# Chain 2 of a hybrid block: when its loads start, how its rows are turned, where its vector products run

## The chip, the core and the metric

The kernel runs on one core of a Trainium2 chip. The metric is the time of one execution on the device in microseconds (us). A core has TensorE (PE: matmuls and transposes into PSUM; PEld is its weight load), VectorE (DVE), ScalarE (ACT), GpSimd (POOL) and SyncE (SP), which run apart and meet at semaphores. Data moves by DMA; here SP, ACT and POOL issue the transfers.

## The reference, cut to what matters

Two layers work on 256 context rows and 512 latent rows of width 1024. Layer 0 has a convolution and pooling mixer and then a mixture of experts (MoE); layer 1 has an mLSTM mixer and another MoE. The change lies between the MoE of layer 0 and the first product of the mixer of layer 1:

```python
for l in range(DEPTH):
    mod_lat = jnp.split((sc @ w_ada[l] + b_ada[l])[:, None, :], 6, axis=-1)
    mod_ctx = jnp.split((scc @ w_ada[l] + b_ada[l])[None, None, :], 6, axis=-1)
    h_lat = modulate(rmsnorm(x_lat, g_mix[l]), mod_lat[0], mod_lat[1])
    ...
        y = moe(jnp.concatenate([h_ctx, h_lat], axis=0), w_router, b_router, w1[l], w3[l], w2[l])
        x_ctx = x_ctx + mod_ctx[5] * y[:n_ctx]
        x_lat = x_lat + mod_lat[5] * y[n_ctx:]
    # layer 1: rmsnorm and modulate again, then mixer_c starts with
    u = h @ w_in          # 768 rows, 1024 -> 4096
```

So each row takes the outputs of its two experts, weighted and gated, is normed over its 1024 elements, modulated by a scale and a shift that are themselves products with w_ada, and goes into the product with w_in_c.

## The kernel before, in words

It is written by hand, one program for each engine, in the order in which the engine is to work; semaphores carry every dependence. There are 768 rows in 6 tiles of 128.

**Experts.** The MoE runs 19 blocks of 128 rows. POOL fetches a block's rows (xg, 512 KB, L911) and writes its result to buf_d (512 KB, L916). After the last fetch, POOL gathers each row's earlier expert output (y1, six gathers of 512 KB, L913); the later one (y0, L928) needs the last block's write, so `gather(2)` waits for moe["done"], a signal that ACT gives when that write has landed.

**Chain 2.** DVE first adds the six y1 tiles to x (`choice(1)`, L2155 and L2156), then for each tile adds y0 (`add`, the same two lines; x_new) and, once ACT has squared and summed the row and taken the root (`norm`: ss, rt), the reciprocal (rs, L2167). ACT scales the row by rs into one of two buffers h (`scaled`; h_rdy). PE transposes h in eight 128 by 128 pieces into PSUM banks 4 and 5 (`to_channels`, L1059), and ACT copies them to hTx (`turned`; ht_rdy). ACT's order is norm(t), scaled(t), turned(t-1).

**Vector products.** The modulation vectors are products of a two-column stationary with pieces of w_ada. An item is 1 MB of w_ada, and `mods(n)` multiplies item n. Items 16 to 19, 20 to 23 and 24 to 27 make one vector each; `vector_out` w = 4, 5, 6 copies them out of PSUM. SP loads items 16 to 23 behind the last uses of expert weights, items 24 to 27 after the first x_new, and craw (2 MB of w_in_c) after the third. PE runs mods 16 to 23 ahead of the first tile and 24 to 27 ahead of the last; after the third tile it transposes vectors 4 and 5 (a_mm, L1469), from which DVE makes mA and mB.

**The mixer's start.** ACT copies the first 128 columns of craw to cw0h, DVE makes the rest, cw0l. Then for eight groups k of channels hTx is modulated to hTy (alternately DVE L2546 and ACT) and split into hTh (ACT) and hTl (DVE, L2555). PE's loop over 16 column tiles ct takes three products (hTh, hTl and the two halves of the weight) for each k; only ct = 0 waits for hTl group by group. The loop goes on to z, 16 tiles more.

A source line of 970 or 1616 is that of a helper (every matmul, every activation); line 1059 is the transpose in `to_channels`.

Of the kernel before, what the change touches and what calls it, by code (L numbers as in the profile page):

```python
# [30 lines left out]
P = 128  # L31
# [102 lines left out]
def program(nc, x, c, ctx_in, c_ctx, w_ada, b_ada, g_mix, g_ffn, g_final, w_in_ab, w_dw_a, b_dw_a, ln_g_a, ln_b_a,  # L134
# [15 lines left out]
    with es:  # L150
# [126 lines left out]
        def chain_arrays(n):  # L277
# [5 lines left out]
            if n == 4:  # L283
# [6 lines left out]
                        h=[at(12288 + D * i, D) for i in range(2)],  # L290
# [148 lines left out]
        def _(sp):  # L439
# [60 lines left out]
            def chain(n):  # L500

                tiles = tiles_of(n)
                for i, (t, j) in enumerate(tiles):
# [230 lines left out]
        def _(pool):  # L734
# [161 lines left out]
            def experts(l):  # L896
# [14 lines left out]
                pool.dma_start(xg, buf_v[:, bass.ds(nb + 1, 1), :].rearrange("p a d -> p (a d)")).then_inc(m["xg"], 16)  # L911
# [4 lines left out]
                pool.dma_start(buf_v[:, bass.ds(nb, 1), :].rearrange("p a d -> p (a d)"), yy).then_inc(m["yst"], 16)  # L916

            def gather(n):

                if n == 2:  # L920
                    pool.wait_ge(moe["done"], 1)
                else:
                    pool.wait_ge(un["copied"], NX * PAIRS)
# [44 lines left out]
        def _(pe):  # L968
# [82 lines left out]
            def to_channels(n, t, j):  # L1051

                src = hall[:, t, :] if n in (1, 3) else CH[n]["h"][j % 2]
                pe.wait_ge(h_rdy, j + 1)
                if j:
                    pe.wait_ge(ht_rdy, j)
                for k in range(KD):
                    part = pairs(src)[:, k // 2, k % 2, :] if n in (1, 3) else src[:, k * P:(k + 1) * P]
                    ins = pe.transpose(ps[:, 4 + k // 4, (k % 4) * P:(k % 4 + 1) * P], part, ident)  # L1059
# [413 lines left out]
            for ct in range(KE):  # L1473
                cols = slice(ct % 4 * P, ct % 4 * P + P)
                pe.wait_ge(c_low, ct + 1)
                if ct >= 4:
# [9 lines left out]
                ins.then_inc(xm_mm, 1)  # L1486
            for z in range(16):
# [126 lines left out]
        def _(act):  # L1614
# [22 lines left out]
            def norm(n, t, j):  # L1637

                s = j % 2
                dst = hall[:, t, :] if n in (1, 3) else CH[n]["h"][j % 4 if n == 4 else s] if n else sqs[s]  # L1640
# [6 lines left out]
                if n == 2 and j - 2 >= tiles_of(n)[0][1]:  # L1647
                    act.wait_ge(tr_rdy, j - 1)
# [6 lines left out]
            def turned(n, t, j):  # L1655
# [7 lines left out]
                go(dst, psf[:, 4 * 512:6 * 512].rearrange("p (k n) -> p k n", n=P), ACT.Copy).then_inc(ht_rdy, 1)  # L1663

            def scaled(n, t, j):

                act.wait_ge(rs_rdy, t + 1)
                go(CH[n]["h"][j % 2], CH[n]["xt"][x_place(n, j)], ACT.Copy, scale=rs[:, j % 2:j % 2 + 1]).then_inc(h_rdy, 1)

            def chain(n):  # L1670
# [3 lines left out]
                for t, j in tl:  # L1674
# [111 lines left out]
            def experts(l):  # L1786
# [62 lines left out]
                go(ss[:, 0:1], ones[:, 0:1], ACT.Copy).then_inc(m["done"], 1)  # L1849

# [98 lines left out]
            await_stores(act, 3)  # L1949
# [3 lines left out]
            for k in range(KD):  # L1953
# [9 lines left out]
                n += 1  # L1963
            for ct in range(1, 4):
                high_slice(ct)
            vector_store(6)
# [96 lines left out]
        def _(v):  # L2063
# [58 lines left out]
            def chain(nn):  # L2122
# [35 lines left out]
                def normed(t, j):  # L2158
# [373 lines left out]

            v.wait_ge(a_mm, 3)
# [344 lines left out]
```

## Time and profile before

| | |
|---|---|
| three runs, median (lowest to highest) | 2461.29 us (2457.35 to 2463.47) |
| the profiled execution, its time and its span | 2461.31 us, 2459.7 us |
| PE, DVE, ACT, POOL busy, share of the span | 94%, 66%, 38%, 17% |
| chain that ended last, by engine | PE 81%, DMA 9%, DVE 4%, ACT 2%, issue 2%, POOL 1% |
| granted clock of TensorE, mean | 0.971 |

PE busy counts overlapping matmuls, so 94% doesn't mean that PE is at its peak. In the 40 slices of the page PE falls below 9 tenths in the first, in the last and in the slice around 1260 us, where the experts have ended and the mixer of layer 1 has not begun: this is the stretch of the change. All times within the execution below are us from the start of the span.

### The profile page before, as it was taken

What the parts mean: (1) busy time and instruction counts of PE and PEld (TensorE: products, weight loads), DVE (VectorE), ACT (ScalarE), POOL (GpSimd) and SP (SyncE); (2) the same over time, 40 slices, a digit from 0 to 9 for tenths busy, and PEclk for the clock granted to TensorE, in tenths of its full rate; (3) what the DMA queues carried; (4) which work ended last, traced back from release to release, by engine and by line L of the source; (5) the groups of instructions that cost most, each with busy time, mean ns of one, the idle gap of its engine ahead of it and who ended that gap; (6) DMA issues with size and microseconds to landing.
All of it is one profiled execution on the core that took longest, in us unless ns stands there. A gap on an engine that the chain in (4) does not pass through costs nothing.

```text
span 2459.7 us, 42712 instructions
## 1 busy us (share of the span) xinstructions
PE 2321.2 (94%) x16387; PEld 1553.2 (63%) x16388; DVE 1625.6 (66%) x2005; ACT 946.8 (38%) x1167; POOL 427.6 (17%) x461
## 2 busy tenths in 40 slices
PE   6999989999999999999969999999999899999984
PEld 3555534457888888888847887666644455555542
DVE  2899985447898889888976651677534633454544
ACT  3000014115777777777754232466421111111111
POOL 0633431220000000000020000211000223233323
PEclk8999989999999999999989999999999899999997
DMA  9111075539999999999992132212543979999997
GB/s 342 58 44 59 34 293 167 182 113 402 421 401 388 380 395 383 385 389 392 378 380 81 62 124 104 87 54 75 193 154 140 412 313 376 404 421 420 420 420 309
DMA packets 154320, 649.12 MB, mean 264 GB/s; under 512 B 27866, under 2 KB 42874, under 8 KB 99458
## 3 DMA queue, kind: packets, MB, share of 16 engines
q1 hardware_dynamic: 126624, 577.40, 59.7%
q0 software_dynamic: 16192, 57.53, 6.5%
q10 hardware_dynamic: 11426, 13.12, 1.5%
q8 instruction: 52, 0.85, 0.1%
q14 instruction: 26, 0.21, 0.0%
HBM read 595.13 MB, written 52.86 MB: 263 GB/s over the span
## 4 chain that ended last, share of the span: by engine, by line
PE 81%; DMA 9%; DVE 4%; ACT 2%; issue 2%; POOL 1%; SPq 0%; ACTq 0%; DVEq 0%; POOLq 0%
PE ps L970 78%; DMA arena<-in_w_dram 6%; DMA chunk<-in_w_ada_dram 1%; ACT arena L1616 1%; DVE arena L2380 1%; PE ps L1212 1%; PE ps L1190 1%; PE ps L1196 1%; DMA arena<-h_d,uix 1%; PE ps L1059 1%; POOL arena L769 0%; DMA buf_d<-arena 0%; PE ps L1586 0%; DMA arena<-in_w_ada_dram 0%; DMA arena<-buf_d,slots 0%
## 5 line engine op out<-in xcount | busy, mean ns | idle before, releaser
L970 PE MATMUL ps<-arena 128*32 128x256 f32 (+5 forms) x10296 | 1188.7, 407 | 38.9 <-DVE arena L2380 12.3
L970 PEld LDWEIGHTS ps<-arena 128*32 128x32 f32 (+1 forms) x10296 | 652.5, 129 | 521.1 <-issue 318.5
L2433 DVE TENSOR_TENSOR wl<-wx,wh 128x2048 fp32r<-128x2048 f32 x228 | 511.1, 2285 | 18.5 <-ACT wh L1616 18.5
L1616 ACT ACTIVATE arena<-ps 128x256 f32<-128x256 f32 (+5 forms) x389 | 176.4, 478 | 864.0 <-PE ps L970 616.9
L1616 ACT ACTIVATE wh<-wx 128x2048 fp32r<-128x2048 f32 x228 | 432.4, 1915 | 80.8 <-PE ps L970 75.9
L2380 DVE COPY arena<-arena 128x2048 f32<-128x2048 f32 x180 | 222.7, 1297 | 273.1 <-PE ps L970 228.8
L970 PE MATMUL ps<-wh,xT 128*128 128x512 f32 x1184 | 379.2, 394 | 1.2 <-issue 0.7
L970 PEld LDWEIGHTS ps<-wh,xT 128*128 128x128 f32 x1184 | 222.5, 188 | 53.1 <-issue 1.2
L2502 DVE SCALAR_TENSOR_TENSOR arena<-arena,par 128x768 f32<-128x768 f32 x232 | 241.1, 1112 | 0.0
L970 PE MATMUL ps<-wl,xT 128*128 128x512 f32 x608 | 239.4, 394 | 0.0
L970 PE MATMUL ps<-wh,gT 128*128 128x512 f32 x608 | 199.5, 399 | 0.0
L1616 ACT ACTIVATE arena<-arena 128x1024 f32<-128x1024 f32 (+3 forms) x53 | 50.0, 947 | 271.0 <-DVE arena L2141 147.6
L970 PEld LDWEIGHTS ps<-wh,gT 128*128 128x128 f32 x608 | 114.4, 188 | 24.9
L970 PEld LDWEIGHTS ps<-wl,xT 128*128 128x128 f32 x608 | 114.2, 188 | 24.8
L970 PE MATMUL ps<-wl,gT 128*128 128x512 f32 x304 | 119.4, 393 | 0.0
L907 POOL DMA_DIRECT2D buf_d<-arena x18 | 9.7, 538 | 600.2 <-ACT arena L1616 600.2
L805 POOL TENSOR_TENSOR arena<-cst,arena 128x128 f32<-128x128 f32 x96 | 45.4, 513 | 297.4 <-PE ps L970 230.7
L1616 ACT ACT_TABLE_LOAD x66 | 84.7, 1283 | 23.6 <-PE ps L970 18.6
L2521 DVE TENSOR_TENSOR cwl<-craw,cwh 128x512 fp32r<-128x512 f32 (+1 forms) x47 | 38.5, 858 | 82.0 <-ACT cwh L1616 81.9
L970 PE MATMUL ps<-hTh,cwh 128*128 128x512 f32 x240 | 81.3, 339 | 0.0
L970 PE MATMUL ps<-hTh,cwl 128*128 128x512 f32 x240 | 80.6, 336 | 0.0
L970 PE MATMUL ps<-hTl,cwh 128*128 128x512 f32 x240 | 80.6, 336 | 0.0
(362 smaller groups left out, 2267.1 us busy)
## 6 DMA issues: line engine op xcount, KB each, us to landing
wx<-in_w_dram SPq DMA_DIRECT2D x228, 1024.0 KB, 8.4
arena<-in_w_dram SPq DMA_DIRECT2D x192, 1024.0 KB, 21.8
arena<-in_w_ada_dram SPq DMA_DIRECT2D x40, 1024.0 KB, 8.6
craw<-in_w_in_c_dram SPq DMA_DIRECT2D x8, 2048.0 KB, 8.7
buf_d<-arena POOLq DMA_DIRECT2D x1, 14848.0 KB, 57.5
arena<-buf_d POOLq DMA_DIRECT2D x19, 512.0 KB, 10.0
buf_d<-arena POOLq DMA_DIRECT2D x19, 512.0 KB, 7.7
arena<-in_w_in_ab_dram SPq DMA_DIRECT2D x8, 1024.0 KB, 12.6
```

Source lines behind the costliest of these rows:

```text
L805: return pool.tensor_tensor(dst.rearrange("p (g o) -> p g o", o=4), bc(cst[:, C_G4:C_G4 + 32], 2, 4), bc(raw[:, m, t], 1, 32), ALU.mult)
L907: pool.dma_start(buf_v[:, bass.ds(b, 1), :].rearrange("p a d -> p (a d)"), yy).then_inc(m["yst"], 16)
L970: return pe.matmul(bank_ap, lhsT, rhs, start=first, stop=last)
L1059: ins = pe.transpose(ps[:, 4 + k // 4, (k % 4) * P:(k % 4 + 1) * P], part, ident)
L1190: ins = pe.transpose(ps[:, 4 + k // 4, (k % 4) * P:(k % 4 + 1) * P], pairs(xg)[:, k // 2, k % 2, :], ident)
L1196: ins = pe.transpose(ps[:, q, k * P:(k + 1) * P], pairs(gg)[:, 2 * q + k // 2, k % 2, :], ident)
L1212: ins = pe.transpose(ps[:, bank, i * P:(i + 1) * P], src.rearrange("t (p i) -> t i p", i=2)[:, i, :], ident)
L1616: return act.activation(out_, in_, f, **kw)
L2380: v.tensor_copy(un_w[g], un_raw[g]).then_inc(un["copied"], 1)
L2433: v.tensor_tensor(wl[:, g], wx[:, g], whs[g % NH].bitcast(F32), ALU.subtract).then_inc(m["low"], 1)
L2502: ins = v.scalar_tensor_tensor(acc[k % 2], src, w, acc[k % 2], ALU.mult, ALU.add)
L2521: v.tensor_tensor(cwl[what], craw[what], cwh[what].bitcast(F32), ALU.subtract).then_inc(c_low, 1)
```

## The change

- The last fetch of expert rows, whose data nobody uses, shrinks from 128 rows to one.
- POOL itself waits for the last block's write and gathers y0; it no longer waits for ACT's signal.
- SP loads items 16 to 19 as before. Items 20 to 23 and the first craw follow the third y0 gather's landing; items 24 to 27 follow the last x_new.
- `scaled` is gone: DVE multiplies the identity by rs (128 by 128, `turn`, two buffers), and PE multiplies the row tile by that diagonal with an ordinary matmul instead of a transpose. Scale and turn become one step. Odd tiles use banks 0 and 1, even ones 4 and 5.
- PE runs mods 20 to 23 behind the third tile (t = 2) and mods 24 to 27 in the mixer, behind ct = 0. The transposes of vectors 4 and 5 come after the last tile. `vector_out(5)` follows ACT's loop; `vector_out(6)`, now from bank 7, follows the high slices 1 to 3; ct = 3 waits for it.
- DVE makes cw0l ahead of mA and mB; ACT waits for the stores of chain 2 after the split and not before it.

```diff
-            for n in range(16, 24):
+            for n in range(16, 20):
                 sp.wait_ge(moe["used"], nb * PAIRS + (n - 16 + 4))
                 item_load(n)
+            sp.wait_ge(y_in[2], y_gathered(2, 2))
+            for n in range(20, 24):
+                item_load(n)
+            sp.dma_start(craw, wc[:, :, 0:512]).then_inc(cw, 16)
...
-                    if n == 2 and i == 0:
-                        sp.wait_ge(x_new, j + 1 - NT)
+                    if n == 2 and i == len(tiles) - 1:
                         sp.wait_ge(u_mm, 21)
                         for k in range(24, 28):
                             item_load(k)
-                    if n == 2 and i == 2:
-                        sp.dma_start(craw, wc[:, :, 0:512]).then_inc(cw, 16)
...
-                pool.dma_start(xg, buf_v[:, bass.ds(nb + 1, 1), :].rearrange("p a d -> p (a d)")).then_inc(m["xg"], 16)
+                pool.dma_start(xg[0:1, :], buf_v[0:1, bass.ds(nb + 1, 1), :].rearrange("p a d -> p (a d)")).then_inc(m["xg"], 16)
...
                 pool.dma_start(buf_v[:, bass.ds(nb, 1), :].rearrange("p a d -> p (a d)"), yy).then_inc(m["yst"], 16)
+                pool.wait_ge(m["yst"], nb * 16 + 16)
+                pool.sem_inc(pool_s, 1)
             def gather(n):
-                if n == 2:
-                    pool.wait_ge(moe["done"], 1)
...
-                src = hall[:, t, :] if n in (1, 3) else CH[n]["h"][j % 2]
+                src = hall[:, t, :] if n in (1, 3) else CH[n]["xt"][x_place(n, j)]
                 pe.wait_ge(h_rdy, j + 1)
-                if j:
+                if n == 2 and t == 1:
+                    pe.wait_ge(u_ev, 5)
+                elif n == 2:
+                    pe.wait_ge(ht_rdy, j - 1)
+                else:
                     pe.wait_ge(ht_rdy, j)
+                b0 = 0 if n == 2 and t % 2 else 4
...
+                        ins = mm(to, src[:, k * P:(k + 1) * P], CH[n]["turn"][j % 2], True, True)
...
-            for n in range(16, 24):
+            for n in range(16, 20):
                 mods(n)
             for t, j in tiles_of(2):
                 to_channels(2, t, j)
-                if t == 4:
-                    for n in range(24, 28):
+                if t == 2:
+                    for n in range(20, 24):
                         mods(n)
-                if t == 2:
+                if t == NT - 1:
                     pe.wait_ge(u_ev, 6)
...
+                if ct == 3:
+                    pe.wait_ge(u_ev, 7)
...
                 ins.then_inc(xm_mm, 1)
+                if ct == 0:
+                    for n in range(24, 28):
+                        mods(n)
...
-                    if n == 2:
-                        scaled(n, t, j)
                     if n == 2 and t:
                         turned(n, t - 1, j - 1)
-                    if n == 2 and t == 0:
-                        vector_out(5)
                 if n == 2:
+                    vector_out(5)
                     act.wait_ge(cw, 16)
                     go(cw0h, craw[:, :, 0:P], ACT.Copy).then_inc(c_high, 1)
-                    vector_out(6)
                     turned(n, t, j)
...
                     if nn == 2:
                         v.reciprocal(rs[:, s:s + 1], rt[:, s:s + 1]).then_inc(rs_rdy, 1)
+                        if j - 2 >= tl[0][1]:
+                            v.wait_ge(tr_rdy, j - 1)
+                        v.wait_ge(rs_rdy, t + 1)
+                        v.tensor_scalar(ch["turn"][s], ident, rs[:, s:s + 1], None, ALU.mult).then_inc(h_rdy, 1)
```

## Rows read from the trace of the kernel before

**Rows 1.** The chain that ended last, 1252 to 1440: start, us, engine and line.
```profile
1252.35 1.03 ACT arena L1616
1254.05 7.32 DMA buf_d<-arena
1261.87 6.51 DMA arena<-buf_d,slots
1292.01 4.65 PE ps L970 x72
1296.65 1.04 PE ps L1059 x8
1312.28 127.10 PE ps L970 x726
```
**Rows 2.** Timeline of DVE: start, us, line, operation, tiles, [idle before, releaser].
```profile
1245.90 2.28 DVE L2433 TENSOR_TENSOR wl<-wx,wh 128x2048 fp32r<-128x2048 f32 x1
1251.62 1.28 DVE L2155 SCALAR_TENSOR_TENSOR arena<-arena,wsel 128x1024 f32<-128x1024 f32 x1 [3.44 <-issue]
...
1265.84 1.22 DVE L2156 TENSOR_TENSOR arena<-arena 128x1024 f32<-128x1024 f32 x1
1268.50 1.28 DVE L2155 SCALAR_TENSOR_TENSOR arena<-arena,wsel 128x1024 f32<-128x1024 f32 x1 [1.44 <-DMA arena<-buf_d,slots]
...
1298.86 1.65 DVE L2546 TENSOR_SCALAR hTy<-hTx,mA,mB 128x256 f32<-128x256 f32 x4 [0.61 <-ACT hTx L1616]
```
**Rows 3.** Timeline of POOL and SP: xg, third y0 gather, items 24 to 27.
```profile
1228.10 0.54 POOL L911 DMA_DIRECT2D arena<-buf_d  x1 [8.77 <-PE ps L970]
...
1264.38 0.94 POOL L928 DMA_INDIRECT arena<-buf_d,slots  x1 [0.30 <-issue]
...
1271.10 2.84 SPq L467 DMA_DIRECT2D arena<-in_w_ada_dram  x4
```
**Rows 4.** Timeline of ACT: a tile's norm, scaled and turned; then cw0h.
```profile
1278.65 1.05 ACT L1616 ACTIVATE arena<-arena 128x1024 f32<-128x1024 f32 x1
...
1279.82 0.30 ACT L1616 ACTIVATE rt<-ss,epsc 128x1 f32<-128x1 f32 x1
1280.42 1.15 ACT L1616 ACTIVATE arena<-arena,rs 128x1024 f32<-128x1024 f32 x1 [0.30 <-DVE rs L2167]
1281.47 1.00 ACT L1616 ACTIVATE hTx<-ps 128x1024 f32<-128x1024 f32 x1
...
1295.94 1.06 ACT L1616 ACTIVATE cw0h<-craw 128x1024 fp32r<-128x1024 f32 x1 [2.29 <-DMA craw<-in_w_in_c_dram]
```
**Rows 5.** DMA issues, us to landing last: xg (1228), item 27 (1273).
```profile
arena<-buf_d POOLq DMA_DIRECT2D x1, 512.0 KB, 7.6
...
arena<-in_w_ada_dram SPq DMA_DIRECT2D x1, 1024.0 KB, 16.8
```
**Rows 6.** DMA issues, little traffic beside: gathers at 2432, 2435; output stores.
```profile
arena<-buf_d,u_slots POOLq DMA_INDIRECT x1, 4.3
...
arena<-buf_d,u_slots POOLq DMA_INDIRECT x1, 5.7
...
out_dram<-arena SPq DMA_DIRECT2D x4, 512.0 KB, 2.6
```
**Rows 7.** Timeline of PE: mods 20 to 23; 24 f32 products; one mods.
```profile
1267.78 1.03 PE L970 MATMUL ps<-arena,scT 128*2 128x256 f32 x8 [6.26 <-DMA arena<-in_w_ada_dram]
...
1269.44 4.88 PE L970 MATMUL ps<-arena,scT 128*2 128x256 f32 x56
...
1563.33 5.62 PE L970 MATMUL ps<-arena 128*128 128x128 f32 x48
1568.88 1.05 PE L970 MATMUL ps<-arena,scT 128*2 128x256 f32 x16
```
**Rows 8.** Stretches of 1 us: busy (count), granted clock, DMA share, GB/s.
```profile
1269.00:1270.00 1.00, 1.00 (x16) 0.43 (x12) 0.96 (x2) 0.00 (x0) 1.00 (x1) 0.50 0.13 53
...
1278.00:1279.00 1.00, 0.10 (x1) 0.14 (x2) 1.00 (x1) 1.00 (x2) 0.00 (x0) 1.00 1.02 418
```

More of the change, by code:

```diff
@@ L289, in chain_arrays @@
                         tmp=at(43120, D), htt=at(44144, KD, P),
-                        h=[at(12288 + D * i, D) for i in range(2)],
+                        h=[at(12288, D)], turn=[at(13312 + P * i, P) for i in range(2)],
                         y=[[at(o + D * i, D) for i in range(NT)] for o in (44144, 6144)])
@@ L916, in experts @@
                 pool.dma_start(buf_v[:, bass.ds(nb, 1), :].rearrange("p a d -> p (a d)"), yy).then_inc(m["yst"], 16)
+                pool.wait_ge(m["yst"], nb * 16 + 16)
+                pool.sem_inc(pool_s, 1)
             def gather(n):
-                if n == 2:
-                    pool.wait_ge(moe["done"], 1)
-                else:
+                if n == 4:
                     pool.wait_ge(un["copied"], NX * PAIRS)
@@ L1051, in to_channels @@
             def to_channels(n, t, j):
-                src = hall[:, t, :] if n in (1, 3) else CH[n]["h"][j % 2]
+                src = hall[:, t, :] if n in (1, 3) else CH[n]["xt"][x_place(n, j)]
                 pe.wait_ge(h_rdy, j + 1)
-                if j:
+                if n == 2 and t == 1:
[3 more added lines that the diff above has]
+                else:
                     pe.wait_ge(ht_rdy, j)
+                b0 = 0 if n == 2 and t % 2 else 4
                 for k in range(KD):
-                    part = pairs(src)[:, k // 2, k % 2, :] if n in (1, 3) else src[:, k * P:(k + 1) * P]
-                    ins = pe.transpose(ps[:, 4 + k // 4, (k % 4) * P:(k % 4 + 1) * P], part, ident)
+                    to = ps[:, b0 + k // 4, (k % 4) * P:(k % 4 + 1) * P]
+                    if n in (1, 3):
+                        ins = pe.transpose(to, pairs(src)[:, k // 2, k % 2, :], ident)
+                    else:
+                        ins = mm(to, src[:, k * P:(k + 1) * P], CH[n]["turn"][j % 2], True, True)
                 ins.then_inc(tr_rdy, 1)
@@ L1639, in norm @@
                 s = j % 2
-                dst = hall[:, t, :] if n in (1, 3) else CH[n]["h"][j % 4 if n == 4 else s] if n else sqs[s]
+                dst = hall[:, t, :] if n in (1, 3) else CH[n]["h"][j % 4 if n == 4 else 0] if n else sqs[s]
                 src = CH[n]["xt"][x_place(n, j)] if n else x0[:, t, :]
@@ L1645, in norm @@
                     act.wait_ge(x_new, j + 1 - NT)
-                if n == 2 and j - 2 >= tiles_of(n)[0][1]:
-                    act.wait_ge(tr_rdy, j - 1)
                 if j >= 2:
@@ L1662, in turned @@
                     dst = (hTx if n == 2 else hT)[:, :, t * P:(t + 1) * P]
[L1663 to L1668, printed above, removed]
+                b0 = 0 if n == 2 and t % 2 else 4
+                go(dst, psf[:, b0 * 512:(b0 + 2) * 512].rearrange("p (k n) -> p k n", n=P), ACT.Copy).then_inc(ht_rdy, 1)
             def chain(n):
@@ L1849, in experts @@
                 go(ss[:, 0:1], ones[:, 0:1], ACT.Copy).then_inc(m["done"], 1)
+                act.wait_ge(m["done"], 1)
             for i in range(3):
@@ L1948, in _ @@
             act.wait_ge(h_rdy, 3 * NT)
-            await_stores(act, 3)
             act.wait_ge(a_mm, 3)
@@ L1963, in _ @@
                 n += 1
+            await_stores(act, 3)
             for ct in range(1, 4):
                 high_slice(ct)
+            vector_out(6)
             vector_store(6)
@@ L2531, in low_chunk @@
                 low(KE + KD * g + k, (slice(None), k, slice(None)))
+            low_slice(0)
             v.wait_ge(a_mm, 3)
@@ L2539, in _ @@
             v.tensor_copy(mB[:].rearrange("p (c h) v -> p c h v", h=2), turned[:, 0, :, :, 0:2]).then_inc(md_v, 1)
-            low_slice(0)
             v.wait_ge(md_v, 8)
@@ L2806 @@
 LN_COLS = (slice(0, S_CTX), slice(S_CTX, S))
-VBANK = (0, 1, 2, 3, 0, 2, 0, 6, 0, 2)
+VBANK = (0, 1, 2, 3, 0, 2, 7, 6, 0, 2)
 ST_OF = [0, 1, 0, 1, None, None, 0, 1, 0, 1]
```

## The prediction

> **What bounds the kernel now.** The page first: PE is below 9 tenths only at both ends and around 1260 us. The chain of waits says why [rows 1]: ACT copies the last block's result at 1252.35, and from 1312.28 on PE alone carries the chain for 127 us. Between lie 60 us in which DMA, DVE, ACT and PE take turns, and only these can shrink. Anything that adds PE work after 1312 is paid in full. The reader is to see four pieces in the 60 us.
>
> First the last block's write (issued 1254.05, 7.3 us) and the first y0 gather (issued 1261.87, 6.5 us) [rows 1]. Both are slow because SP's loads run beside them: with little beside them gathers land in 4.3 and 5.7 us and a store of 512 KB in 2.6 us [rows 6]. Second DVE: it starts the y1 sums at 1251.62, ends them at 1267.06 and waits 1.44 us for y0 until 1268.50 [rows 2]; so the DMA path is only 1.4 us later than DVE's own. Third six tiles at ACT's pace: Square, root, scaled, turned, 3.8 us from 1278.65 to 1282.47 [rows 4]. Fourth the end: mods 24 to 27 hold PE for 4.65 us ahead of the last tile [rows 1], craw lands only when cw0h starts at 1295.94 [rows 4], and DVE begins to modulate at 1298.86 [rows 2]. From there to 1312.28 it is 13.4 us of splitting, which the change leaves alone.
>
> I make the sum against the profiled execution, 2461.31 us with a span of 2459.7; the median of the runs is 2461.29, so nothing has to be shifted. Runs spread by about 3 us to either side; 0.3% (7.4 us) is about what a measurement can tell from no change.
>
> **Part 1: y1 and the smaller fetch.** xg lands at 1235.7 (1228.10 + 7.6) [rows 3, 5], the six gathers behind it by 1251.62, when DVE starts [rows 2]: 2.65 us for each 512 KB of POOL's queue. Without xg the gathers end one place earlier, at 1249.0; DVE is free at 1248.18 [rows 2]. The six sums take 15.4 us as before and end at 1264.4. If nothing comes of it they end at 1267.1; the earliest is 1263.6.
>
> **Part 2: write and gather.** SP now has only items 16 to 19 out, which were landing when the write began. The write costs between 2.6 [rows 6] and 7.3; I take 3.3, the 2.6 plus POOL's own issue, because little is left beside it. POOL's own wait in place of ACT's signal saves some 0.2 us. First gather issued 1257.65, landed 1262: before DVE is ready. So DVE decides, and the first `add` starts at 1264.4, not at 1268.50: **4.1 us earlier**. The third gather is issued 2.5 us after the first (1264.38 against 1261.87 [rows 1, 3]) and takes 5.7: 1265.9. Its bounds are 1263.7 (2.6 and 4.3) and 1270.9 (today's 7.3 and 6.5).
>
> **Part 3: the tiles.** `scaled` (1.15 us [rows 4]) leaves ACT. DVE gets a product of 128 by 128: no row has it; 128 by 256 takes 0.41 [rows 2], so at most that; I take 0.3. DVE then needs 2.57 (sums) + 0.5 = 3.1 us for a tile, ACT 2.5. PE's eight transposes took 1.04 us [rows 1]; the eight products are f32. 24 of this size are 48 instructions in 5.62 us [rows 7]: two passes, 0.234 us each, so 2.0 us for a tile at full clock, and some 3.6 at half (passes doubled). With two pairs of banks this fits DVE's pace. Tile 2 leaves PE at about 1279. The last x_new is at 1264.4 + 2.5 + 5 x 3.1 = 1282.4.
>
> The page "TensorE: Matmul & The Clock Gate" of the Trainium skill (Terms) says that transpose mode is four times faster for FP32 than an ordinary matmul, which speaks against this exchange. By that a tile would cost 3.9 us; it is the fourth rival below. The rows show a factor of two.
>
> **Part 4: mods 20 to 23 behind tile 2.** This decides. They were done by 1274.3 in a time when PE had nothing else; now PE waits for them with tiles 3 to 5 queued behind. Their loads start when the third gather has landed, 1265.9. The nearest row is the four items 24 to 27: issued from 1271.10 [rows 3], the last lands at 1273.5 + 16.8 = 1290.3 [rows 5], 19.2 us. One gather and one store of x (512 KB, 1.25 us each at 418 GB/s) fewer run beside them now: 16.6, so **1282.5**. The floor is 4 MB at 418 GB/s [rows 8] and some 2 us to land: 12. The four mods cost 4.3 at full clock (1.05 each and the bias), and 6.5 from 1267.78 to 1274.32 [rows 7], where PE had stood and the granted clock was 0.50, its 1.2 GHz level [rows 8]. At 1278, with PE idle, it was still 1.00 [rows 8]. PE stands for about 3 us here, so either may come: I take 5.0. PE goes on at 1287.5, tile 3 ends at 1289.5.
>
> What is late next is ACT's order: norm(5) stands behind turned(3), which waits for tile 3. So turned(3) 1.05, norm(5) 1.5, reciprocal and diagonal 0.6, tile 5 2.05, turned(5) 1.05 [durations from rows 4 and above], and 0.4 because DVE now makes cw0l first and mA, mB behind the vectors' transposes: 6.7 us in a row. DVE modulates from **1296.2**, against 1298.86: 2.7 us gained of the 4.1.
>
> **Part 5: mods 24 to 27 in the mixer.** Their 4.65 us leave the gap (that is in the walk above) and come back as 4.3 behind ct = 0, where PE is the bound: +4.3 in full. If ct = 1 had idle time they would be free; the chain shows none.
>
> **At nothing.** Craw now follows item 23 by some 5.6 us, as it did item 27: 1288, and ACT wants it at 1292; 4 us of cover. Items 24 to 27 start at about 1284 behind craw and the stores, some 8 MB at 418 GB/s: 1304, wanted at 1311; if that cover goes, PE stands after ct = 0. SP's new wait has only these loads and the x stores behind it; POOL's new wait only the gathers; DVE's wait for PE ahead of diagonal 5 only cw0l; ACT's wait for the stores comes, by this walk, some 8 us after the last one lands; ct = 3 waits for a copy that is done two column tiles earlier.
>
> **Sum:** 2461.3 - 2.7 + 4.3 = **2462.9 us**.
>
> **Rivals.** (1) The loads come early. Third gather at 1263.7 and 12 us for the items: mods follow tile 2 at 1279.2, at full clock end at 1283.5, and modulating starts at 1292.2. Shift -6.7, with part 5 -2.4: 2458.9. For it: DMA ran at 418 GB/s at 1278 [rows 8]; against it: items 24 to 27 took 19 us. 25%.
> (2) Slower: the loads come late, because what thins out is only SP's part. With today's 7.3 and 6.5 the third gather lands at 1270.9, 19.2 us put the items at 1290.1, the mods take 6.5, and modulating starts at 1305.3: +6.4 + 4.3, 2472. It is slower by 0.3% from an arrival of the items at 1288.3 on. For it: four items that were loaded under the write now lie behind it. 12%.
> (3) The mixer hides mods 24 to 27, for instance because the split for ct = 1 was late anyway: 2458.6. Against it stands the unbroken chain from 1312.28. 6%.
> (4) An f32 product costs four passes of 0.117 us: 3.9 us for a tile, twice on the path: +3.8, 2466.7. Against it: the count of 48. 3%.
> (5) More is gained than the rows show, both (1) and (3) and a faster split with the clock up, which no row bounds: 2453 or less. 6%.
> My own case keeps 48%, with 2460 to 2466.
>
> **Numbers.** Cases (1), (3), (4) and mine lie within 0.3% of today: 82%. Slower 12%, faster 6%. The range of 8 in 10 reaches below (1) by the spread of the runs and into (2): 2456.5 to 2470.
>
> **What will show it.** Right: the first `add` at 1264 to 1265; the third gather at 1266 and mods 20 at 1281 to 1284 after a wait of PE for the load; norm(5) after turned(3); modulating at 1295 to 1297; 72 small products behind ct = 0, and the chain PE alone from there. Wrong: y1 ending at 1251.6 as before; mods 20 right behind tile 2 (case 1) or after 1288 (case 2); a tile of 3.9 us on PE at full clock; PE idle behind ct = 0, for items 24 to 27 or for the split.

## The result and the profile after

The changed kernel takes 2468.04 us (median of 8 runs, 2465.98 to 2471.32), the kernel before 2460.96 us (2457.35 to 2463.47): a ratio of 1.0032 with an interval of 1.0023 to 1.0042. It is slower by some 7 us, where 2462.9 was forecast; the time lies inside the forecast range, near its upper end. Measured once more beside other kernels (e8 below) it was 2466.71 against 2460.80, 1.0019 (1.0010 to 1.0028). So the loss is between 2.5 and 10 us, most likely 5 to 7.

The profiled execution has a span of 2468.4 us and a time of 2470.18. Two profiles differ already ahead of the changed stretch: the last product of the experts ends at 1252.23 in the kernel before, 0.12 us ahead of ACT's copy [rows 1], and at 1253.05 after. In the text below "at E + 16.3" means 16.3 us behind that end, and only such times are compared. The last product in both, and the first product of ct = 1 in the kernel before:

```profile
1251.83 0.40 PE L970 MATMUL ps<-wh,gT 128*128 128x512 f32 x1
...
1313.49 0.50 PE L970 MATMUL ps<-hTh,cwh 128*128 128x512 f32 x1
```

```profile
1252.65 0.40 PE L971 MATMUL ps<-wh,gT 128*128 128x512 f32 x1
```

The chain of waits of the changed kernel, from the last expert product to the mixer (start, length, what); it answers to [rows 1]:

```profile
1253.17 1.03 ACT arena L1630
...
1254.88 2.98 DMA buf_d<-arena
...
1257.90 1.14 issue
...
1261.56 5.49 DMA arena<-buf_d,slots
...
1268.62 16.31 DMA arena<-in_w_ada_dram
...
1284.98 7.75 PE ps L971 x88
...
1304.02 26.02 PE ps L971 x180
```

The write that took 7.32 us takes 2.98, as SP's loads are out of its way (with the loads early again, in e1 below, it takes 8.4). In place of DVE's sums and ACT's tiles the chain now holds a load: items 20 to 23, which SP issues when the third gather has landed. It holds the path for 17.9 us, from 1267.06 to 1284.94. From 1304.02 PE alone carries the chain, from within ct = 0 on, where before it did so from 1312.28 [rows 1]. PE's own rows show the wait and what follows (start, length, shape and count, idle time ahead and what ended it):

```profile
1272.28 5.55 PE L971 MATMUL ps<-arena 128*128 128x128 f32 x32 [14.14 <-DVE arena L2177]
1279.18 2.05 PE L971 MATMUL ps<-arena 128*128 128x128 f32 x16 [1.35 <-DVE arena L2177]
1284.98 0.61 PE L971 MATMUL ps<-arena,scT 128*2 128x256 f32 x8 [3.75 <-DMA arena<-in_w_ada_dram]
...
1285.84 4.89 PE L971 MATMUL ps<-arena,scT 128*2 128x256 f32 x56
1290.66 3.84 PE L971 MATMUL ps<-arena 128*128 128x128 f32 x32
1295.85 2.05 PE L971 MATMUL ps<-arena 128*128 128x128 f32 x16 [1.35 <-DVE arena L2177]
...
1302.03 0.47 PE L971 MATMUL ps<-hTh,cw0h 128*128 128x512 f32 x1 [3.69 <-DVE hTl L2565]
...
1314.25 0.61 PE L971 MATMUL ps<-arena,scT 128*2 128x256 f32 x8
...
1315.11 3.21 PE L971 MATMUL ps<-arena,scT 128*2 128x256 f32 x56
1318.24 0.50 PE L971 MATMUL ps<-hTh,cwh 128*128 128x512 f32 x1
```

Behind tile 2 PE stands 3.75 us for the load; mods 20 to 23 then take 5.68 us, and tiles 3 and 4 follow. Behind ct = 0 stand mods 24 to 27: 1314.25 to 1318.24, 3.99 us, with no wait for their load, and ct = 1 follows at once. ACT and DVE show who queued behind tile 3 (the same columns):

```profile
1292.75 1.02 ACT L1630 ACTIVATE hTx<-ps 128x1024 f32<-128x1024 f32 x1 [9.10 <-PE ps L971]
```

```profile
1266.83 1.28 DVE L2161 SCALAR_TENSOR_TENSOR arena<-arena,wsel 128x1024 f32<-128x1024 f32 x1
...
1271.94 0.29 DVE L2177 TENSOR_SCALAR arena<-cst,rs 128x128 f32<-128x128 f32 x1
...
1295.24 0.16 DVE L2173 RECIPROCAL rs<-rt 128x1 f32<-128x1 f32 x1 [10.27 <-ACT rt L1630]
...
1299.07 1.65 DVE L2556 TENSOR_SCALAR hTy<-hTx,mA,mB 128x256 f32<-128x256 f32 x4 [0.31 <-ACT hTx L1630]
```

ACT waits 9.10 us for tile 3 and only then makes the Square of norm(5), at 1293.67, and DVE's reciprocal for it starts at 1295.24. The first sum of y0 is at E + 13.8 (E + 16.3 before, [rows 2]), modulating starts at E + 46.0 (46.6 before) and ct = 1 at E + 65.2 (61.3 before). So of the 2.5 us that the DMA path and DVE gained, 0.6 arrive at the split, and 3.9 us are lost by ct = 1.

All kernels of this study in these terms, each from one profile; the last columns come from the timed runs, against the runs of the kernel before beside them (e2 and e9 leave out products of vector 6, so only their profiles up to there are used):

| kernel | first y0 sum | modulating | ct = 1 | median less before's | ratio (95%) |
|---|---|---|---|---|---|
| before | E + 16.3 | 46.6 | 61.3 | | |
| changed | 13.8 | 46.0 | 65.2 | +7.1 | 1.0032 (1.0023 to 1.0042) |
| changed, again | 13.8 | 45.4 | 64.0 | +5.9 | 1.0019 (1.0010 to 1.0028) |
| e1 loads early | 17.1 | 43.8 | 62.5 | +2.6 | 1.0008 (0.9999 to 1.0017) |
| e2 a quarter of vector 6 | 13.7 | 45.5 | 64.1 | | |
| e9 half of vector 6 | 13.9 | 47.1 | 64.4 | | |
| e3 before, products added | 16.1 | 46.8 | 65.5 | +3.5 | 1.0016 (1.0007 to 1.0025) |
| e12 before, small fetch | 15.4 | 46.0 | 60.7 | +1.3 | 1.0004 (0.9995 to 1.0013) |
| e6 before, diagonal | 15.7 | 44.6 | 59.1 | -1.3 | 0.9998 (0.9989 to 1.0007) |
| e7 before, place | 16.1 | 45.3 | 60.6 | -3.2 | 0.9986 (0.9977 to 0.9995) |
| e4 early and split | 17.0 | 39.8 | 58.0 | -3.5 | 0.9985 (0.9976 to 0.9994) |
| e5 craw first | 19.9 | 44.8 | 59.4 | +0.7 | 0.9996 (0.9986 to 1.0006) |
| e10 between products | 16.9 | 39.6 | 58.8 | -0.5 | 0.9998 (0.9989 to 1.0007) |
| e11 craw second | 15.9 | 39.9 | 54.5 | -2.6 | 0.9989 (0.9980 to 0.9998) |

One profile and a median of some ten runs agree here to about 5 us (furthest apart in e5, profiled at 2456.40 with a median of 2461.47). Mechanisms are read below from the profiles, gains and losses from the timed runs.

### The profile page after: what moved, and what is told of

The parts are those of the page before. It is cut to its first block, busy times and chain, and to the rows that moved or that the text cites. A ratio compares the mean times of both kernels' runs of the same rounds, so it can differ in the third digit from the quotient of the medians.

```text
span 2468.4 us, 42812 instructions
## 1 busy us (share of the span) xinstructions
PE 2329.9 (94%) x16435; PEld 1562.2 (63%) x16436; DVE 1628.5 (66%) x2011; ACT 940.6 (38%) x1161; POOL 428.4 (17%) x461
## 4 chain that ended last, share of the span: by engine, by line
PE 84%; DMA 8%; DVE 4%; issue 2%; ACT 1%; POOL 1%; SPq 1%; ACTq 0%; DVEq 0%; POOLq 0%
PE ps L971 80%; DMA arena<-in_w_dram 4%; DMA arena<-in_w_in_ab_dram 1%; PE ps L1221 1%; DMA arena<-in_w_ada_dram 1%; ACT arena L1630 1%; PE ps L1199 1%; PE ps L1205 1%; DVE arena L2390 1%; PE ps L1066 0%; POOL arena L770 0%; SPq L447 0%; PE ps L1600 0%; DMA arena<-h_d,uix 0%; DVE arena L2160 0%
## 5 line engine op out<-in xcount | busy, mean ns | idle before, releaser
L971 PE MATMUL ps<-arena 128*32 128x256 f32 (+4 forms) x10392 | 1210.3, 408 | 52.5 <-DVE arena L2177 16.8
L971 PEld LDWEIGHTS ps<-arena 128*32 128x32 f32 (+1 forms) x10392 | 668.9, 131 | 540.3 <-issue 321.2
L806 POOL TENSOR_TENSOR arena<-cst,arena 128x128 f32<-128x128 f32 x96 | 45.4, 514 | 284.3 <-PE ps L971 216.9
## 6 DMA issues: line engine op xcount, KB each, us to landing
arena<-buf_d POOLq DMA_DIRECT2D x18, 512.0 KB, 10.2
```

The costliest lines, as they stand in the source:

```text
L806: return pool.tensor_tensor(dst.rearrange("p (g o) -> p g o", o=4), bc(cst[:, C_G4:C_G4 + 32], 2, 4), bc(raw[:, m, t], 1, 32), ALU.mult)
L971: return pe.matmul(bank_ap, lhsT, rhs, start=first, stop=last)
```

## The experiments

The theory after this profile: the changed kernel loses because mods 24 to 27 are paid in full in the mixer, while the late loads of items 20 to 23 eat what the DMA path gained. Rivals: the late loads are worth it; the products are hidden; a shift at ct = 1 grows later, because the whole lost more than 3.9. "The split" below is the work of ACT and DVE from modulating to the last hTl; chain 3 is the norm ahead of the second MoE, and the units are the work of that MoE.

### e1: the loads early again

```diff
-            for n in range(16, 20):
+            for n in range(16, 24):
                 sp.wait_ge(moe["used"], nb * PAIRS + (n - 16 + 4))
                 item_load(n)
             sp.wait_ge(y_in[2], y_gathered(2, 2))
-            for n in range(20, 24):
-                item_load(n)
             sp.dma_start(craw, wc[:, :, 0:512]).then_inc(cw, 16)
```

> The changed kernel with one part undone: items 16 to 23 are again loaded together as the last weights come free; craw still follows the third gather, and the vector products stay where the change put them. Theory (the late loads make PE stand 3.75 us behind tile 2, and norm(5) queues behind that): the write costs some 7 us again and the first sum of y0 starts at about 1268.5 instead of 1266.8, but mods 20 to 23 follow tile 2 without a wait at about 1281 and end at 1286, DVE modulates at about 1295 instead of 1299: some 4 us less than the changed kernel, 2464. Rival (the write and the gathers are worth more than PE's wait): modulating at 1299 or later, 2468 or more.

PE in this kernel; mods 20 to 23 start at 1283.93:

```profile
1281.95 2.05 PE L969 MATMUL ps<-arena 128*128 128x128 f32 x16 [0.49 <-DVE arena L2175]
1283.93 0.61 PE L969 MATMUL ps<-arena,scT 128*2 128x256 f32 x8
...
1284.79 3.21 PE L969 MATMUL ps<-arena,scT 128*2 128x256 f32 x56
1287.93 3.84 PE L969 MATMUL ps<-arena 128*128 128x128 f32 x32
```

The write takes 8.4 us again and the first sum is 3.3 us later than in the changed kernel, yet modulating is 2.2 us earlier and ct = 1 2.7 us earlier; the whole is 2463.83, as the theory had it. (By the ratios in the table that is clear of the first measurement of the changed kernel; the interval of the second overlaps.) Mods 20 to 23 follow tile 2 without a wait and take 4.0 us where they took 5.7. So the late loads give 3.3 us to DVE's sums and take 5.5 back on the way to modulating; at ct = 1 they cost 2.7 us against the first profile of the changed kernel, and 1.5 against the second.

### e2 and e9: what the moved products cost

```diff
+                cs = range(1) if w == 6 else range(4)
                 for i in range(2):
-                    for c in range(4):
+                    for c in cs:
...
```

> The changed kernel, with three quarters of the products of mods 24 to 27 left out (three of the four column groups of vector 6, so that vector is not computed there). It leaves 18 of 72 passes. Theory (PE is the bound behind ct = 0, the products are paid in full): the group shrinks from 4.0 to about 1.0 us, ct = 1 starts 3.0 us earlier, the whole falls by 3.0 to about 2465. Rival 1 (a shift here grows in the later stages, which would explain that the whole lost 7 us where this place lost 4): 5 us or more, 2463 or less. Rival 2 (the products hide behind the split for ct = 1): no change, 2468.

PE behind ct = 0:

```profile
1310.69 0.59 PE L971 MATMUL ps<-arena,scT 128*2 128x256 f32 x2
1311.12 0.59 PE L971 MATMUL ps<-bada,cst 128*2 128x256 f32 x2
1311.55 3.19 PE L971 MATMUL ps<-arena,scT 128*2 128x256 f32 x14
1314.67 0.50 PE L971 MATMUL ps<-hTh,cwh 128*128 128x512 f32 x1
```

Eighteen passes take 1310.69 to 1314.67, 3.98 us, as long as 72. The theory's 1.0 us is refuted, but not the theory: the edit took away no time at all. The four column groups, which write to four different groups of rows of the bank, run side by side, and the price is that of the 18 steps. e9 takes steps away instead:

```diff
-                for i in range(2):
+                for i in range(1 if w == 6 else 2):
                     for c in range(4):
...
```

> The changed kernel with half of the contraction of vector 6 left out (of each of mods 24 to 27 the products of the first 128 rows stay, those of the second go), so vector 6 is only half summed; it goes into the norm of the second layer ahead of the router, so from the units on the times are not comparable. The run with one column group instead of four kept its group at 4.0 us with 18 of the 72 passes: the four column groups run side by side, and the price is that of the 18 steps. Theory: 10 steps stay, the group takes 10 x 0.22 = 2.2 us, ct = 1 starts 1.8 us earlier than in the two looks at the changed kernel (63.98 and 65.19 behind the last expert product), at 62.2 to 63.4: paid in full. Rival (the group's time is hidden, or set by something else than its steps): the group at 4 us, or ct = 1 still at 64 to 65.

```profile
1316.12 0.61 PE L971 MATMUL ps<-arena,scT 128*2 128x256 f32 x8
1316.56 0.61 PE L971 MATMUL ps<-bada,cst 128*2 128x256 f32 x8
1316.99 1.48 PE L971 MATMUL ps<-arena,scT 128*2 128x256 f32 x24
1318.39 0.50 PE L971 MATMUL ps<-hTh,cwh 128*128 128x512 f32 x1
```

With 10 steps the group takes 2.27 us, and ct = 1 follows at once: paid in full, 0.22 us a step. That ct = 1 was to come at E + 62.2 to 63.4 failed (64.4), because modulating came at E + 47.1: mods 20 to 23 took 6.5 us here, 1286.16 to 1292.66, at the lower clock from their start. From modulating to ct = 1 it is 17.3 us, where the two profiles of the changed kernel have 19.2 and 18.6. (The whole takes 2497.52 us in e2 and 2477.76 in e9; from the units on these are not comparable.)

### e3: the same products added to the kernel before

```diff
                 ins.then_inc(xm_mm, 1)
+                if ct == 0:
+                    ...  # 32 products ps[32 * c:, 7] += scT x hTh[:, 2 * j + i, 0:256], 4 biases
```

> The kernel before, with 72 passes of the shape of mods 24 to 27 (products of the transposed vectors with 256 columns of hTh, and their biases) added behind ct = 0 into a bank that is free there. Theory (paid in full, and a shift stays as large as it is): ct = 1 starts 4.0 us later, the whole is 2461 + 4 = 2465. Rival 1 (a shift of 4 us grows later): 2468. Rival 2 (hidden): 2461.

```profile
1312.41 0.61 PE L970 MATMUL ps<-hTh,scT 128*2 128x256 f32 x8
...
1313.28 3.21 PE L970 MATMUL ps<-hTh,scT 128*2 128x256 f32 x56
1316.41 0.50 PE L970 MATMUL ps<-hTh,cwh 128*128 128x512 f32 x1
```

4.00 us at this place, ct = 1 at E + 65.5 against 61.3, and 4.4 us at the end of the span; the whole is 2464.68 against 2461.23. Paid in full, not hidden, and a shift here does not grow on its way. With e9 that refutes the second rival, and by itself the third: from ct = 1 to the 48 products of chain 3 shown below it is 574.9 to 575.4 us in this kernel, the one before and both profiles of the changed one.

### e7 and e6: the place alone, the diagonal alone

```diff
                 to_channels(2, t, j)
-                if t == 4:
+                if t == NT - 1:
                     for n in range(24, 28):
                         mods(n)
...
```

> The kernel before with one thing moved: mods 24 to 27 run behind the last tile, in the time in which DVE and ACT split, instead of ahead of it (vector 6 goes to bank 7 and is taken out behind the split). Loads, transposes and scaled are those of the kernel before. Theory (the place of the products decides): tile 5 is free 4.65 us earlier, at 38.8 behind the last expert product; what is late next is craw, which landed only at 43.7, so cw0h holds turned(5) and modulating starts at about 45.5 instead of 46.6: 1 us gained, 2460. If craw had been waited for by chance only, modulating starts at 42 and the whole is 2457. Rival (PE in the split is not free: the products delay the first product of ct = 0): ct = 1 later than 61.3, 2461 or more.

e6 has the diagonal turn and the two pairs of banks of the changed kernel, with its late copy of vector 6 from bank 7, its order of cw0l ahead of mA and mB, and its later wait of ACT for the stores; loads, fetch, POOL's wait and the place of all mods are as before.

> The kernel before with the diagonal turn and the two pairs of banks alone: loads, fetch, waits of POOL, mods 16 to 23 ahead of the tiles and mods 24 to 27 ahead of the last tile as in the kernel before (vector 6 in bank 7 and taken out late, as the changed kernel has it). Theory (a tile takes 2.9 us instead of 3.8, but mods 24 to 27 stand ahead of the last tile and their items land 38 us behind the last expert product, craw at 43.7): tile 4 ends 4 us earlier, mods 24 to 27 wait for their load and end at 42.5 instead of 43.4, DVE modulates at 45.5 instead of 46.6; the whole within 1.5 us of the kernel before, 2460. Rival (the turn was what set the end of the stage): modulating at 43 or earlier, 2457 or less.

The longest piece in the chain of each, first of e7, then of e6:

```profile
1273.88 19.04 DMA craw<-in_w_in_c_dram
```

```profile
1275.39 17.95 DMA craw<-in_w_in_c_dram
```

Modulating at E + 45.3 and E + 44.6, where 45.5 was expected of both. Each removes what held the end of the stage, and each meets craw, which both kernels issue behind the third sum of y0 and behind four items: the chain names it for 18 to 19 us, up to ACT's copy to cw0h. The place alone makes the kernel faster by 0.14% (0.05 to 0.23): 3.2 us in the median, more than the 1 us that was expected and the 0.7 us at ct = 1. The diagonal alone makes no difference that the runs show.

### e4: both, with the loads early

Against the changed kernel, cut; the loads of items 20 to 23 are early as in e1, and items 24 to 27 are loaded behind the first sum.

```diff
-            for n in range(16, 20):
+            for n in range(16, 24):
                 mods(n)
             for t, j in tiles_of(2):
                 to_channels(2, t, j)
-                if t == 2:
-                    for n in range(20, 24):
-                        mods(n)
                 ...
+            for n in range(24, 28):
+                mods(n)
             for ct in range(KE):
```

> The diagonal turn, the pairs of banks, the small fetch and POOL's wait of the changed kernel, but items 16 to 23 loaded together and mods 16 to 23 ahead of the tiles as in the kernel before, items 24 to 27 loaded behind the first store of x, and mods 24 to 27 behind the turned vectors, in the time in which DVE and ACT split the first tile and PE has nothing to do. Theory (what the change lost are the late loads and the place of the products): tiles at 2.9 us each from a first sum at 1268.5, norm(5) without a wait behind turned(3), DVE modulates at about 1291.5, mods 24 to 27 end ahead of the first product of ct = 0 at 1295, ct = 1 starts at 1306.5 against 1313.5 in the kernel before: 2454. Rival (with all loads early, the gathers and craw come late again, or items 24 to 27 land behind 1295): modulating at 1296 or later, 2459 to 2464.

PE at the end of the stage:

```profile
1291.03 2.05 PE L970 MATMUL ps<-arena 128*128 128x128 f32 x16 [0.22 <-DVE arena L2173]
1292.92 0.60 PE L1474 MATMUL ps<-cst,arena 128*128 128x128 f32 x4
1298.42 0.87 PE L970 MATMUL ps<-arena,scT 128*2 128x256 f32 x8 [4.90 <-DMA arena<-in_w_ada_dram]
```

Modulating at E + 39.8, 6.8 us ahead of the kernel before: the tiles follow each other every 2.9 us, the last 2.3 us behind its neighbour, and craw, which comes behind the third gather, is there. But items 24 to 27 land only at 1298.37, E + 43.9, so PE stands 4.90 us and the first product of ct = 0 waits for the mods until 1304.10, where the split alone would have let it start at 1297.2. Expected were 2454, measured 2457.70 against 2461.23. The rival's wait was there, though not its time of modulating. Still this version beats both kernels, and it is 6.1 us shorter than e1, measured beside it.

### e5, e10 and e11: what holds e4

These edits are shown against e4, and cut: e5 and e11 no longer load items 24 to 27 behind the first sum, and e5 gives POOL's wait back to ACT's signal. e5:

```diff
-            sp.wait_ge(y_in[2], y_gathered(2, 2))
-            sp.dma_start(craw, wc[:, :, 0:512]).then_inc(cw, 16)
...
             sp.wait_ge(moe["done"], 1)
+            sp.dma_start(craw, wc[:, :, 0:512]).then_inc(cw, 16)
+            sp.wait_ge(y_in[0], y_gathered(2, 0))
+            sp.wait_ge(u_mm, 21)
+            for n in range(24, 28):
+                item_load(n)
...
```

> The kernel with early loads and the products in the split, with three changes more: craw is loaded as soon as the last block's write has landed (the trace shows the DMA engines at 70 to 370 GB/s from 1266 to 1280 there, against 410 before), items 24 to 27 behind the first y0 gather instead of the first sum, and POOL waits again for ACT's signal instead of doing its own wait. Counted from the last product of the experts, that kernel modulated at 39.8 us, had items 24 to 27 at 43.9, and began ct = 1 at 58.0. Theory (there the items hold PE, and with it the first product of ct = 0, 6.8 us past the split): items at 36, mods 24 to 27 done by 43, ct = 0 from 42.8, bound by the split as in the kernel before (14.7 us from modulating to its end): ct = 1 at 54.5, the whole 3.5 us less, 2454. Rival (craw and the items take the DMA engines from the gathers of y0, the sums wait): modulating at 42 or later, ct = 1 at 57 or later, 2457 or more.

Its chain of waits, the first and the fourth gather of y0:

```profile
1259.78 9.02 DMA arena<-buf_d,slots
...
1269.06 10.19 DMA arena<-buf_d,slots
```

The rival came true. A gather of some 5 us takes 9 to 10 beside craw (2 MB) or the items (4 MB) on SP's queue, the first sum starts at E + 19.9, and modulating at E + 44.8. The whole is 2461.47, no faster than the kernel before. e10:

```diff
-            for n in range(24, 28):
-                mods(n)
...
+                    if ct == 0 and k % 2 == 0:
+                        mods(24 + k // 2)
```

> The kernel with early loads and the products in the split (modulating at 39.8 behind the last expert product, items 24 to 27 at 43.9, ct = 1 at 58.0), with mods 24 to 27 put between the products of ct = 0: one behind the products of k = 0, 2, 4 and 6 each. There PE stands for the split between two k (0.7 us of 1.4 at full clock). Theory: ct = 0 starts at 42.8, the first mods wait 1 us for their item, the rest fits between; PE has 8.4 + 4.0 us of work in 11.7 us of split, so ct = 1 starts at 55.5 to 56: 2 us less, 2455.5. Rival (the granted clock is at its lower level behind the pause, as it was in ct = 0 of the changed kernel from 1304 to 1310, and PE is the bound): ct = 1 at 58 or later, 2458.

PE from the first mods on (the products of ct = 0 between them are left out):

```profile
1298.03 1.03 PE L970 MATMUL ps<-arena,scT 128*2 128x256 f32 x8
...
1303.44 1.04 PE L970 MATMUL ps<-arena,scT 128*2 128x256 f32 x16
```

The rival again: the first mods and the products of k = 0 run at half the rate (1298.03 to 1300.69, 2.7 us for what takes 1.35 at full clock), behind a pause of PE of 3.79 us ahead of ct = 0; by the time it is at full clock the split is ahead of it and PE is the bound. ct = 1 at E + 58.8, the whole 2458.84, the same as before within the interval. e11:

```diff
-            sp.wait_ge(y_in[2], y_gathered(2, 2))
+            sp.wait_ge(y_in[0], y_gathered(2, 0))
             sp.dma_start(craw, wc[:, :, 0:512]).then_inc(cw, 16)
+            sp.wait_ge(y_in[2], y_gathered(2, 2))
+            sp.wait_ge(u_mm, 21)
+            for n in range(24, 28):
+                item_load(n)
...
```

> The same kernel (early loads, products in the split), with craw loaded behind the first y0 gather instead of the third and items 24 to 27 behind the third instead of the first sum. With craw ahead of the first gather the first two gathers took 9.0 and 10.2 us and modulating came at 44.75. Theory (the first gather starts the sums at 17, the later ones have 2.6 us of slack in DVE's 2.9 us a tile): craw makes the second and third gather 1 to 3 us late, modulating at 40 to 41, items 24 to 27 land at 41 instead of 43.9, ct = 1 at 55.5 to 57, 2456. Rival (any load beside the gathers costs DVE as much as it gives PE): modulating at 42 or later, ct = 1 at 58 or later, 2458 or more.

```profile
1295.67 0.61 PE L969 MATMUL ps<-arena,scT 128*2 128x256 f32 x8 [2.21 <-DMA arena<-in_w_ada_dram]
...
1299.67 0.50 PE L969 MATMUL ps<-hTh,cw0h 128*128 128x512 f32 x1
...
1308.88 0.50 PE L969 MATMUL ps<-hTh,cwh 128*128 128x512 f32 x1
```

As the theory had it (in e5 the second gather took 9.5 us and the third 10.2): the fourth gather takes 9.3 us and DVE waits for it, but the first sum had come 1.1 us earlier than in e4; modulating stays at E + 39.9, the items land at E + 41.3, and ct = 1 starts at E + 54.5, 6.8 us ahead of the kernel before. The timed runs give 2456.74 against 2459.37: 0.11% faster (0.02 to 0.20), less than this one profile promises; e4, e7 and e11 cannot be told apart by their medians.

### e8 and e12: the rest of the loss

> The changed kernel once more, on the chip of the runs beside it. Its first profile shows ct = 1 3.9 us later than the kernel before, counted from the last expert product, 1.8 us more where the granted clock fell earlier within the same 48 products of chain 3, and 1.7 us more in the units, which wait for their weights. Theory (3.9 us belong to the change, what comes later is scatter): 2465, ct = 1 at 64 to 65 and the later pieces of another size. Rival (the later pieces belong to the change): 2468 again, with both later pieces as they were.

The changed kernel's second profile has ct = 1 at E + 64.0 and the same late piece in chain 3 as the first. The median, 2466.71, lies between the two expectations, and each had one of the two later pieces right. The piece that stayed lies at 48 products of PE that stand ahead of the last tile's transposes; the rows of the kernel before, of the changed kernel and of its second profile:

```profile
1888.43 5.91 PE L970 MATMUL ps<-arena 128*128 128x32 f32 x48
```

```profile
1893.66 7.67 PE L971 MATMUL ps<-arena 128*128 128x32 f32 x48
```

```profile
1893.05 8.17 PE L971 MATMUL ps<-arena 128*128 128x32 f32 x48
```

The granted clock falls to 0.50 within these products, in the kernel before some 5.6 us behind their start, in the changed kernel some 3.5 (by the clock in stretches of 2 us). In e3, which is shifted by 4.2 us, the same products take 6.11. Of the four profiles of the changed stretch three (with e2) have 1.8 to 2.3 us more here than the kernel before, and e9 0.4; the other kernels have -0.1 to +1.6. So it is no price of the shift as such, and the changed kernel does not meet it in every profile. From the end of these products to the end of the span it is 1.7 us more than before in the first profile and no more in the second; the other kernels that compute all products have from 2.0 us less to 3.3 us more (e1). So that piece is scatter.

```diff
-                pool.dma_start(xg, buf_v[:, bass.ds(nb + 1, 1), :]...
+                pool.dma_start(xg[0:1, :], buf_v[0:1, bass.ds(nb + 1, 1), :]...
```

> The kernel before with the small fetch alone (the last fetch of xg brings one row instead of 128). In all nine profiles of kernels with the small fetch the y1 sums start 1.6 to 1.8 us ahead of the last expert product, in the four with the whole fetch 0.6 to 1.2; and in the same nine, far ahead, one DVE operation near 409 us beside POOL's products takes 3.13 us, where it takes 2.42 in the other four. Theory: the fetch alone makes y1 about 1 us earlier (not the 2.6 of the prediction: the DMA engines are full there, and 512 KB at 410 GB/s are 1.3 us), the first y0 sum stays at 16 us because the gather comes later than the y1 sums end, and the later pieces stay as in the kernel before; the operation near 409 us takes 3.13 us: 2461 to 2462. Rival 1 (the step near 409 us belongs to another part of the change): 2.42 us there, 2461. Rival 2 (y1 was what held the first sum): modulating 1 us earlier, 2460.

One row near 409 us, where POOL's products run beside DVE, first of the kernel before, then of e12:

```profile
406.19 2.42 DVE L2174 SCALAR_TENSOR_TENSOR arena<-arena,rs 128x1024 f32<-128x1024 f32 x1
```

```profile
405.05 3.12 DVE L2174 SCALAR_TENSOR_TENSOR arena<-arena,rs 128x1024 f32<-128x1024 f32 x1
```

The small fetch alone starts the y1 sums at E - 1.7 instead of E - 0.6 (E - 1.0 to E - 1.2 in e3, e6 and e7, which have the whole fetch too); the first sum of y0 comes at E + 15.4 where 16 was expected, and it modulates 0.6 us earlier. It also brings the 0.7 us at 409 us, 820 us ahead of the edited fetch, as in all ten profiles of kernels with that fetch and in none of the four without. From the start of that operation to E the ten take 846.5 us on average and the four 845.8, so the 0.7 us reach E. Beside it POOL's MEMSET ahead of its products takes 0.20 us in the ten and 0.18 to 0.19 in the four. Why, no row shows. In the median it is +1.3 us, with an interval that holds zero.

## Why the prediction was right or wrong

**Part 1** was too large. y1 came 1.1 us earlier than in the kernel before, not 2.6, and e12 gives the same 1.1; against e3, e6 and e7, which have the whole fetch too, it is only 0.5 to 0.7. The step took 2.65 us for each 512 KB from POOL's queue alone; but SP's loads filled the same DMA engines, and 512 KB at the 410 GB/s that ran there are 1.3 us. That this is the reason was not tried apart.

**Part 2** was right in its pieces and too large in its sum. The write takes 2.98 us (3.3), the third gather lands at E + 14.0 (1265.9, E + 13.7). DVE is what starts the y0 sums, as foreseen, but 2.5 us earlier, not 4.1, because of part 1. POOL's own wait, taken at 0.3 us, costs 1.14 in the chain, where ACT's signal took 0.5: a loss of 0.65 us, not a gain of 0.2.

**Part 3** was right. The diagonal takes 0.29 us (0.3), a tile 2.05 us of PE at full clock (2.0), two passes for each product, against the eight transposes' 1.04 us [rows 1]: a factor of two. The fourth rival is refuted. The page "TensorE: Matmul & The Clock Gate" of the Trainium skill (Terms) calls transpose mode four times faster for FP32; an estimate by that would be some 4 us for a tile, and the trace does not agree.

**Part 4** had the right mechanism and was 2 us short. The items landed 17.9 us behind the third gather, not 16.6 (SP takes 1.6 us to issue four, and the last needs 16.3); the mods took 5.7, 5.6, 5.7 and 6.5 us in four profiles (the changed kernel, its second profile, e2, e9), not 5.0, as the granted clock fell to its 1.2 GHz level after the wait. Then the walk of 6.7 us from tile 3 to modulating was 6.3. Modulating was to be at 1296.2, E + 44.0; it was at E + 46.0, 45.4, 45.5 (e2) and 47.1 (e9). The gain of 2.7 us is one of 0.6 to 1.3, and in e9 a loss of 0.4.

**Part 5** was right: +4.3 in full was forecast, 3.99 measured, and e3 and e9 show the same from both sides. In ct = 0 itself the lower clock cost up to 0.6 us more, in the first profile from 1304 to 1310:

```profile
1304.00:1306.00 2.00, 1.98 (x6) 1.70 (x7) 1.80 (x4) 1.97 (x4) 0.00 (x0) 0.50 0.06 23
```

(Stretch, length, busy time of PE, PEld, DVE, ACT and POOL, then the granted clock and the DMA engines.) "At nothing" held for craw (landed 1290.3, wanted 1296.2) and for items 24 to 27, which PE found landed.

**The sum** was +1.6; by the same steps the profiles give +3.9, +2.9 (e2) and +2.7 at ct = 1. The term that was mis-sized is the gap's gain, by 1.4 to 2.1 us (3.1 in e9). The rest, some 3 us between ct = 1 and the medians, stands in no term of the forecast; that the time still lies in the range is owed to the width of the range and not to the sum. The rest has two candidates in rows: 0.7 near 409 us with the small fetch, and some 2 in chain 3 by the clock, which e9 does not have. With them the two profiles come to 6.4 and 5.7. The first is shown by e12 in a profile, though not in its median; the second was not tried apart. The table holds a third hint: the median's shift less that of ct = 1 is -0.2 to +4.2 us, 2.3 on average, in the eight measurements with the small fetch, and -2.5 to +0.9, -0.8 on average, in the three without (e3, e6, e7). So the small fetch may cost more than 0.7 us outside this stretch; with one profile for each measurement that is not shown.

**The rivals.** (2) is the one that the measurement is nearest to, but not with its own cause: the items came at 1284.1 on the scale of the kernel before, ahead of the 1288.3 from which it was to decide. (1) would have needed them by 1279, when tile 2 was done. (3), products hidden in the mixer, is refuted by e3 and e9. (5), more gain than the rows show, was not met.

**Its own signs.** The wait of PE for the load came, norm(5) behind turned(3), and the 72 products behind ct = 0. On the scale of the kernel before (0.82 us less) the first `add` came at 1266.0 and not at 1264 to 1265, and modulating at 1298.2 and not at 1295 to 1297.

**What the forecast did not ask.** It costed each edit, but not the other order of the same edits: with the loads as before, the mods ahead of the tiles, and mods 24 to 27 in the split, PE has 3.7 us of nothing to do in the changed kernel too (1298.3 to 1302.0). There the pause alone would not have helped: items 24 to 27, issued from 1286.7 on behind the late loads, land from 1297.6 to about 1305. e4 and e11 load early, put the products into the pause and are faster than both kernels.

## What to carry to other kernels

Moving work off the path pays only where it is put into time that its engine has left over; in a stage that is bound by that engine, 4 us moved are 4 us paid, and the place to look for is a pause that lies between, like the split here. A load that is taken out of the way of one transfer has to arrive somewhere else: write down who waits for it there, and who is queued behind that wait on the same engine and on the next. Where the DMA engines are full, don't count a removed transfer at its share of the queue it stood in: here that was 2.65 us, its bytes at the full rate are 1.3, and 0.5 to 1.1 were measured.

## What the runs showed of the hardware

- Products with two output rows, spread over four column groups of PE, run side by side: 18 passes of one group take 3.98 us, 72 passes of four take 3.99, and 40 passes in 10 steps 2.27.
- The same 48 products take 5.84 (e7) to 8.17 us (second profile of the changed kernel); in the three rows shown the time goes by where within them the granted clock falls to 0.50.
- A wait of POOL for its own write is followed by 1.14 us until the next gather is issued (changed kernel); a wait for ACT's signal, sent when the same write has landed, by 0.5 in all (kernel before).
- The first three gathers of 512 KB take 4.4 to 5.5 us with little beside them (changed kernel), and 9.0 to 10.2 beside the 2 MB of craw (e5).
- The size of one fetch at 1228 us goes with 2.42 or some 3.13 us for a DVE operation near 409 us, in fourteen profiles without exception; no row says why.
